# Branch outputs of a hybrid DeltaNet/mLSTM step: squares and gate functions moved to other stages, gating 512 wide

## The diff under test

- `gate_of(n)` names the projection tiles 40 to 55, the two gates. ScalarE applies Silu or Sigmoid to the finished tile in `ob`, GpSimd multiplies it by the channel gain before its store, so DRAM holds finished gates.
- The last two tiles of the projection are stored by SyncE, on a semaphore of their own; GpSimd's 86 others go as before. The transposition and store of the late vectors come one pair later.
- mLSTM: SyncE fetches the first step's tiles before the states, and loads both gates after the states. GpSimd raises `ready` before it clears `o_ml`, which gets a semaphore of its own. At the end of each step ScalarE takes the squares of one token tile of the DeltaNet output, with sums by head.
- Branch outputs: ScalarE takes the squares of mLSTM and scales mLSTM; VectorE scales DeltaNet tile by tile and multiplies transposed banks (512 columns) by the gate; the mLSTM latent tokens, which are reordered, stay at 128 columns. TensorE uses 8 banks instead of 6.

```diff
@@ -156,6 +156,15 @@
 VECTOR_PAIR = 21
+
+
+def gate_of(n):
+
+    if T_Z <= n < T_MO:
+        return ACT.Silu, V_DNG
+    if T_MO <= n < T_GA:
+        return ACT.Sigmoid, V_MLG + n - T_MO
+    return None
 HI_SLOTS = 3
@@ -341,6 +350,9 @@
                             load_mod(3 * p + 1 + MOD_AFTER.index(j))
+                for b in range(2):
+                    sp.wait_ge(s["out_made"], MADE * N_PAIRS - 1 + b)
+                    sp.dma_start(k.d_proj[N_TILES - 2 + b], ob[b][:]).then_inc(k.last_stored, 16)
@@ -350,9 +362,9 @@
                                      ).then_inc(s["h_high"], 1)
-                for n in range(N_TILES):
+                for n in range(N_TILES - 2):
                     p = (n - PAIR_TILE) // 2
-                    if p == VECTOR_PAIR + 2 and n % 2 == 0:
+                    if p == VECTOR_PAIR + 3 and n % 2 == 0:
                         pool.wait_ge(s["vec_copied"], 1)
@@ -365,6 +377,11 @@
                         pool.wait_ge(s["out_made"], MADE * p + 7)
+                    if gate_of(n):
+                        gain = k.chan[:, gate_of(n)[1]:gate_of(n)[1] + 1]
+                        pool.wait_ge(s["gated_out"], n - T_Z + 1)
+                        pool.tensor_tensor(ob[n % 2][:], ob[n % 2][:], gain.to_broadcast([P, T]), ALU.mult)
+                        pool.drain()
                     pool.dma_start(k.d_proj[n], ob[n % 2][:]).then_inc(stored[n % 2], 16)
@@ -686,10 +703,15 @@
                                        ).then_inc(s["p1_copied"], 1)
+                    if gate_of(na - 1):
+                        act.activation(ob[1][:], ob[1][:], gate_of(na - 1)[0]).then_inc(s["gated_out"], 1)
                     for j in range(7):
                             part_high(*divmod(m, 7))
+                        if j == T4 and gate_of(na):
+                            act.wait_ge(s["out_made"], MADE * p + 6)
+                            act.activation(ob[0][:], ob[0][:], gate_of(na)[0]).then_inc(s["gated_out"], 1)
                         if p == 0 and j == T1:
@@ -1045,8 +1067,7 @@
                 sp.wait_ge(k.rows_out, 16)
-                for b in range(2):
-                    sp.wait_ge(k.proj_stored[b], 16 * (N_TILES // 2))
+                sp.wait_ge(k.last_stored, 32)
                 sp.wait_ge(prompt_done, 4)
...
@@ -1376,20 +1399,25 @@
             def _(sp):
+                def fetch(d, tile):
+                    sp.dma_start(staged[d][:], k.d_proj.rearrange("m p t -> p m t")[
+                        :, T_MLQ:T_MLQ + 16, bass.ds(tile * P, P)]).then_inc(landed[d], 16)
+
+                for d in range(2):
+                    fetch(d, 0)
                 for d in range(2):
-                def load(step, tiles, _):
-                    for d in range(2):
-                        if not isinstance(step, int):
-
-                            bank[d]["A"].wait_filled(sp, step + -1, "NP3")
-                        sp.dma_start(staged[d][:], k.d_proj.rearrange("m p t -> p m t")[
-                            :, T_MLQ:T_MLQ + 16, bass.ds(tiles[d] * P, P)]).then_inc(landed[d], 16)
-                steps(sp, load)
+                for g, t0 in ((k.z_gate, T_Z), (k.mo_gate, T_MO)):
+                    sp.dma_start(g[:], k.d_proj[t0:t0 + 8].rearrange("m p t -> p m t")).then_inc(gates_in, 16)
+                with sp.Fori(0, TT - 1) as i:
+                    for d, tile in enumerate((i + 1, i * -1 + (TT - 1))):
+                        bank[d]["A"].wait_filled(sp, i, "NP3")
+                        fetch(d, tile)
+                sp.wait_ge(gates_in, 32)
                 sp.wait_ge(prompt_done, 1)
@@ -1405,8 +1433,9 @@
                     pool.memset(m[0][d][:], 0.0)
+                pool.drain().then_inc(s[0]["ready"], 1)
                 pool.memset(k.o_ml[:], 0.0)
-                pool.drain().then_inc(s[0]["ready"], 1)
+                pool.drain().then_inc(o_zeroed, 1)
@@ -1514,6 +1543,9 @@
                                            scale=inter[d][:, h:h + 1]).then_inc(bank[d][fq].emptied, 1)
+                    for h in range(H_DN):
+                        act.activation(square[:, h, :], col(k.o_dn[:], tiles[0], h * P, (h + 1) * P), ACT.Square,
+                                       accum_out=col(k.dn_ms[:], tiles[0], h, h + 1))
                 steps(act, body)
@@ -1575,6 +1607,8 @@
                         dve.drain()
+                        if x == 0:
+                            dve.wait_ge(o_zeroed, 1)
                         for h in range(4):
@@ -1599,90 +1633,86 @@
...
+        square = sb("ml_square", [P, TT, H_ML, DV_ML])
+        ml_ms = sb("ml_ms", [P, TT, H_ML])
+        dn_rs, ml_rs = sb("dn_rs", [P, TT, H_DN]), sb("ml_rs", [P, TT, H_ML])
+        dn_rooted, ml_rooted, ml_rs_made, dn_scaled, ml_scaled, turned, read = (k.sem("bo_" + n) for n in (
+            "dn_rooted", "ml_rooted", "ml_rs_made", "dn_scaled", "ml_scaled", "turned", "read"))
+        BANKS = 8
+
+        def bank(b, t, half):
+            return k.bank[(2 * TT * b + 2 * t + half) % BANKS]
+
+                act.activation(dn_rs[:], k.dn_ms[:], ACT.Sqrt, bias=k.eps, scale=1.0 / P).then_inc(dn_rooted, 1)
+                for t in range(TT):
+                    for h in range(H_ML):
+                        act.activation(square[:, t, h, :], k.o_ml[:, t, h * DV_ML:(h + 1) * DV_ML], ACT.Square,
+                                       accum_out=ml_ms[:, t, h:h + 1])
+                act.drain()
+                act.activation(ml_rs[:], ml_ms[:], ACT.Sqrt, bias=k.eps, scale=1.0 / DV_ML).then_inc(ml_rooted, 1)
+                act.wait_ge(ml_rs_made, 1)
+                for t in range(TT):
+                    for h in range(H_ML):
+                        v = k.o_ml[:, t, h * DV_ML:(h + 1) * DV_ML]
+                        op = act.activation(v, v, ACT.Copy, scale=ml_rs[:, t, h:h + 1])
+                    op.then_inc(ml_scaled, 1)
+                def scale_dn(t):
+                    v = k.o_dn[:, t, :].rearrange("p (h n) -> p h n", n=P)
+                    dve.tensor_tensor(v, v, per_head(dn_rs[:, t, :], P), ALU.mult).then_inc(dn_scaled, 1)
+
+                def gate(b, t):
+                    y, g = ((k.yaT, k.z_gate), (k.ybT, k.mo_gate))[b]
+                    for half in range(2):
+                        dve.wait_ge(turned, 2 * TT * b + 2 * t + half + 1)
+                        src, cs = h4(bank(b, t, half)[:]), slice(4 * half, 4 * half + 4)
+                        if b == 1 and t > 0:
+                            w0, wn = (t - 1) * (P // ROWS), P // ROWS
+                            for j in range(4):
+                                def raster(a):
+                                    return a[:, 4 * half + j, NP_TOK:T].rearrange("p (r c) -> p c r", r=ROWS)[
+                                        :, w0:w0 + wn, :]
+                                op = dve.tensor_tensor(raster(y), src[:, j, :].rearrange("p (c r) -> p c r", r=ROWS),
+                                                       raster(g), ALU.mult)
+                        else:
+                            tokens = slice(t * P, (t + 1) * P)
+                            op = dve.tensor_tensor(y[:, cs, tokens], src, g[:, cs, tokens], ALU.mult)
+                        op.then_inc(read, 1)
+
+                dve.wait_ge(dn_rooted, 1)
+                dve.reciprocal(dn_rs[:], dn_rs[:])
+                dve.drain()
+                scale_dn(0)
+                for t in range(TT):
+                    if t + 1 < TT:
+                        scale_dn(t + 1)
+                    gate(0, t)
+                    if t == 2:
+                        dve.wait_ge(ml_rooted, 1)
+                        dve.reciprocal(ml_rs[:], ml_rs[:])
+                        dve.drain().then_inc(ml_rs_made, 1)
+                for t in range(TT):
+                    gate(1, t)
+
+            @block.tensor
+            def _(pe):
+                for b, (o, scaled) in enumerate(((k.o_dn, dn_scaled), (k.o_ml, ml_scaled))):
+                        pe.wait_ge(scaled, t + 1)
+                            n = 2 * TT * b + 2 * t + half
+                            if n >= BANKS:
+                                pe.wait_ge(read, n - BANKS + 1)
+                                mm = pe.transpose(bank(b, t, half)[:, j * P:(j + 1) * P], o[:, t, c * P:(c + 1) * P],
@@ -2491,6 +2521,8 @@
+            k.z_gate, k.mo_gate = (sb(front, n, [P, 8, T]) for n in ("z_gate", "mo_gate"))
+            k.dn_ms = sb(front, "dn_ms", [P, TT, H_DN])
```

More of the change, by code:

```diff
@@ L268, in phase_front @@
                                    "b11_in", "b12_in", "b21_in", "b22_in", "t_sum", "part_high", "part_low",
-                                   "part_summed", "p1_copied", "out_made", "slot_in")}
-        k.rows_out = k.sem("rows_out")
+                                   "part_summed", "p1_copied", "out_made", "slot_in", "gated_out")}
+        k.rows_out, k.last_stored = k.sem("rows_out"), k.sem("last_stored")
         vec_rows = rows[:, 0:P]
@@ L512, in _ @@
```

(24 more changed lines are left out.)

## What the kernel has to compute

```python
# DeltaNet: 8 heads of 128; mLSTM: 4 heads of 256; both 640 x 1024
y_a = rmsnorm(o_dn, p['dn_onorm'][l]) * silu(dz)       # dz, mo: slices of proj = h @ w_in + b_in
y_b = rmsnorm(h_ml, p['ml_onorm'][l]) * sigmoid(mo)
y = sigmoid(ga) * (y_a @ p['w_up_a'][l]) + sigmoid(gb) * (y_b @ p['w_up_b'][l])
```

## Where the time went without the edit

| | |
|---|---|
| median of 3 runs | 3671.08 us (3667.51 to 3673.53) |
| profiled execution: own time, span | 3677.44 us, 3675.6 us |
| TensorE (PE) matmul busy | 3365.8 us (92%) |
| VectorE (DVE) busy | 2379.5 us (65%) |
| ScalarE (ACT) busy | 1749.4 us (48%) |
| GpSimd (POOL) busy | 305.6 us (8%) |
| branch-output stretch, 1916 to 1985 us | PE 16.86 us busy, DVE 59.15, ACT 16.65, granted PE clock 0.57 |
| first merge stretch after 2010 us, 2010 to 2060 us | PE 50.00 us busy, granted clock 1.00 |

### One profiled run, no edit

One profiled execution on the slowest core, in us unless ns is written; L12 is line 12 of the kernel. 1 busy time (PEld: TensorE's weight loads), 2 busy tenths in 40 slices (PEclk: granted clock), 3 DMA queues, 4 the chain that ended last, 5 costly groups with the idle time before them and its releaser, 6 DMA issues. The chain is left out here.

```text
span 3675.6 us, 49680 instructions
## 1 busy us (share of the span) xinstructions
PE 3365.8 (92%) x19747; PEld 2764.0 (75%) x19747; DVE 2379.5 (65%) x2580; ACT 1749.4 (48%) x2121; POOL 305.6 (8%) x320
## 2 busy tenths in 40 slices
PE   5899999999999997999665999996999999999994
PEld 0799998888888997889544998874666666666663
DVE  1577456655565664555577334466888888888886
ACT  2444223323323334655323223443777777777774
POOL 0000000000000003241100100000010010010001
PEclk8999999999999998999887999986999999999997
DMA  9322325566663322211342533575999999999997
GB/s 414 132 91 95 125 76 192 206 205 211 208 209 119 113 104 66 69 34 34 81 109 98 176 112 138 217 294 187 372 394 381 399 385 388 399 381 394 397 377 290
DMA packets 181120, 796.74 MB, mean 217 GB/s; under 512 B 17492, under 2 KB 75092, under 8 KB 101604
## 3 DMA queue, kind: packets, MB, share of 16 engines
q1 hardware_dynamic: 162772, 701.71, 51.4%
q0 software_dynamic: 17328, 87.63, 7.1%
q10 hardware_dynamic: 864, 5.27, 0.3%
HBM read 732.10 MB, written 62.46 MB: 216 GB/s over the span
## 5 line engine op out<-in xcount | busy, mean ns | idle before, releaser
L2390 DVE TENSOR_TENSOR expert_lo<-expert_ring,expert_hi 128x2048 fp32r<-128x2048 f32 x384 | 879.4, 2291 | 159.1 <-ACT expert_hi L2327 155.7
L2327 ACT ACTIVATE expert_hi<-expert_ring 128x2048 fp32r<-128x2048 f32 x384 | 735.9, 1917 | 251.2 <-PE bank L2274 228.5
L2272 PE MATMUL bank<-expert_hi,xeT_hi 128*80 128x512 f32 x1024 | 403.8, 394 | 1.2 <-DVE xeT_lo L2395 1.2
L2273 PE MATMUL bank<-expert_lo,xeT_hi 128*80 128x512 f32 x1024 | 402.0, 393 | 0.0
L2274 PE MATMUL bank<-expert_hi,xeT_lo 128*80 128x512 f32 x1024 | 399.2, 390 | 0.0
L451 PE MATMUL bank<-h_hi,part_hi 128*128 128x320 f32 x960 | 302.0, 315 | 6.7 <-DVE part_lo_b L829 3.7
L451 PE MATMUL bank<-h_lo,part_hi 128*128 128x320 f32 x960 | 298.9, 311 | 0.0
L658 ACT ACTIVATE part_hi<-part_x 128x1024 fp32r<-128x1024 f32 x120 | 127.4, 1062 | 247.5 <-PE bank L451 232.8
L1895 ACT ACTIVATE merge_w_hi<-merge_ring 128x2048 fp32r<-128x2048 f32 x48 | 92.0, 1916 | 308.3 <-PE bank L1821 161.5
L829 DVE TENSOR_TENSOR part_lo_x<-part_x,part_hi 128x1024 fp32r<-128x1024 f32 x120 | 147.1, 1226 | 141.1 <-ACT part_hi L658 133.6
L451 PE MATMUL bank<-s_hi,part_hi 128*128 128x320 f32 x720 | 226.7, 315 | 0.0
(11 more groups left out here) (387 smaller groups left out, 7377.9 us busy)
## 6 DMA issues: line engine op xcount, KB each, us to landing
expert_ring<-d_wgate SPq DMA_DIRECT2D x128, 1024.0 KB, 6.8
expert_ring<-d_wup_e SPq DMA_DIRECT2D x128, 1024.0 KB, 7.8
expert_ring<-d_wdown SPq DMA_DIRECT2D x128, 1024.0 KB, 10.4
mod_slot<-d_wmod SPq DMA_DIRECT2D x60, 1024.0 KB, 7.1
part_b<-d_win SPq DMA_DIRECT2D x90, 512.0 KB, 3.6
front_ring<-d_wmod SPq DMA_DIRECT2D x36, 1024.0 KB, 8.1
merge_ring<-d_wout SPq DMA_DIRECT2D x32, 1024.0 KB, 4.9
front_ring<-d_win SPq DMA_DIRECT2D x29, 1024.0 KB, 4.8
```

The costliest lines, as they stand in the source:

```text
L2272: pe.matmul(out[0:CAP, :], a_hi, hi, start=first, stop=False)
L2273: pe.matmul(out[0:CAP, :], a_hi, lo, start=False, stop=False)
L2327: act.activation(w_hi[n % NSPLIT][:], w[:, n % NSLOT].rearrange("p (k n) -> p k n", n=HALF), ACT.Copy).then_inc(s["we_high"], 1)
L2390: dve.tensor_tensor(w_lo[n % NSPLIT][:], w[:, n % NSLOT].rearrange("p (k n) -> p k n", n=HALF), w_hi[n % NSPLIT][:].bitcast(F32), ALU.subt ...
```

## Forecast, written ahead of the run

The prediction took the branch outputs as one VectorE chain of 57.6 us ahead of the merge's barrier; 3671 - 27.5 (that phase) - 5.5 (mLSTM's opening) = 3638 us, 8 times in 10 between 3627 and 3650.

## Measured

The kernel now needs 1.3% less time.

The changed kernel takes 3622.73 us (median of 4 runs, 3617.72 to 3629.41), the kernel before 3672.31 us (4 runs beside it, 3667.51 to 3675.54): ratio 0.9865, 95% interval 0.9849 to 0.9880. That is 49.6 us less, against 33 us predicted, and 4 us outside the predicted range. The two profiled executions lie further apart than the medians, 3675.6 and 3620.5 us of span, 55.1 us.

| stretch | before, us | after, us | difference |
|---|---|---|---|
| start to the end of pair 6 of the projection | 758.59 | 756.45 | -2.1 |
| pairs 7 to 19 (the gate tiles are finished in 7 to 14) | 372.08 | 381.27 | +9.2 |
| pairs 20 to 22 (late vectors) | 85.57 | 75.65 | -9.9 |
| pairs 23 to 29 | 171.26 | 171.45 | +0.2 |
| from there to DeltaNet's first instruction | 12.50 | 4.84 | -7.7 |

A forecast was written before the change was run, and what follows sets the result against it.

The forecast's parts named there:

- Squares, scaling and gating: Branch outputs, between mLSTM and merge: VectorE's chain of 57.6 us shrinks to a stage of 30 us, saving 27.5 us.
- The opening of mLSTM: Start of mLSTM: TensorE's 13.34 us wait for first tiles; fetched first, they come some 6 us earlier, counted as 5.5 us.
- The last stores by SyncE move nothing.: End of the projection: storing the last tiles by SyncE was given no gain in the sum.
- The added work has room.: Projection and mLSTM: ScalarE's 232.8 us wait covers about 13 us of gate functions; squares, below 4 us per step, also fit.
- The way to end slower: Projection: gate functions delay ScalarE's next weight part; 2.5 us at each of 16 tiles loses 40 us, giving 3678 us; slower 0.02.

## Looking back

### Why the prediction was too small

The time fell because the phase of the branch outputs, one chain on VectorE in front of a barrier, shrank from 57.9 to 25.1 us; with the squares put back on VectorE alone it grew again by 20.8 us and the kernel took 3647.11 us instead of 3622.73. That much was foreseen. The forecast of 3638 us (33 us less) nevertheless missed 3622.73 (49.6 us less), since two gains that were called nothing or not seen are worth 17.6 us together and the main term came out 5.4 us larger, while one cost that was called nothing is worth 5 us for certain and 9 us at most. The size of the miss is thus a sum of misses both ways.

- *Squares, scaling and gating: 27.5 us.* The mechanism was right, the size too small: 32.9 us. The new phase was put at 30 us and took 25.1. The 3 us that VectorE was to wait for the squares didn't come: its waits from its first instruction in the phase to its last come to 0.2 us. ScalarE's 20 squares and 20 scalings were put at 17 to 19 us and took 16.2 (0.40 us from one to the next, as each read of the sum lies under the next square), and the mLSTM gating was put at 12 us and took 10.2. VectorE's scaling and gating of DeltaNet were put at 12 us and took 12.5. Besides the squares' 20.8 us, the width of 512 brings 2.1 us (measured by gating 128 columns at a time: 27.2 us for the phase), and the remaining 10 us are, by the two traces, the scaling of mLSTM by ScalarE, one pass of 5.49 us, and gatings with two operands instead of three: 128 columns cost 0.26 us with the gain in them, 0.20 us without. The gate functions, Silu and Sigmoid, left this phase too, and what that brought it wasn't measured. They took ScalarE 11.5 us here before (two passes of 4.47 us and two table loads of 1.28), and ScalarE is now in use from the phase's start for 19.1 of 25.1 us; an estimate from these is that the phase would have lasted some 30 us with them.
- *The opening of mLSTM, the first tiles fetched ahead of the states: 5.5 us.* Right: 5.0 us, and 5.2 us came back when the states were fetched first again.
- *"The last stores by SyncE move nothing."* This step failed. DeltaNet begins 7.7 us earlier after the projection's last pair. VectorE idled 8.48 us at that barrier before, 0.82 us after. The row that said so was in the profile of before: GpSimd issued its last store at 1391.86 us and its next instruction came at 1400.01. In between it was in the drain that stands ahead of the barrier, for 7.68 us. With SyncE storing last, from the last pair to DeltaNet took 4.84 us, and 4.86 us when the gate functions were left out as well; with GpSimd storing last it took 12.50 us in the kernel before and 8.45 us in the changed one, where the drain lasted 3.62 us. GpSimd's multiplications of the gate tiles, each with a drain of its own, make the later drain shorter (7.18 us without them, 2.67 us with them); whether the multiplication or its drain does it wasn't separated. The Trainium skill, "DMA: Bandwidth & Descriptors", section "SWDGE vs HWDGE vs iDMA", says that GpSimd's transfers are prepared by software on its own cores and SyncE's by dedicated hardware with a faster setup. The direction agrees: behind its last store SyncE's drain took 0.12 us in the changed kernel, and in landing time the two differ by only 0.2 us (2.4 and 2.2 us).
- *The late vectors.* The prediction didn't speak of them, and they are worth 9.9 us. In the projection, whose tiles are made in pairs, TensorE transposed a few vectors that VectorE made in the same pair, waited 7.45 us for them and then ran at a granted clock of 0.50 for some 5 us. One pair later it waits for nothing. With the transposition and store put back one pair earlier, and nothing else, the kernel took 3637.35 us.
- *"The added work has room."* Failed for the gate functions. The prediction set 13 us of work against 232.8 us of ScalarE's idle time, but what counts is when the output buffer comes free: the next pair may not write it before its store has landed. At the first gate tile GpSimd's drain behind its multiplication took 5.62 us and the store 7.4 us to land, ScalarE waited 7.93 us for the buffer, and this pair of tiles took 33.90 us instead of 28.20 (28.70 us with the functions left out). At the later 15 tiles the drain took 2.41 us at most, ScalarE waited for no store, and no cost is shown: the 12 pairs behind took 347.4 us with the functions and 348.1 without. The pairs with gate tiles and those behind took 9.2 us more than before in the profile; 4.5 of them came back with the functions left out, the rest is open. The median fell by 7.1 us with the functions left out, within overlapping intervals. The squares in mLSTM had room: the phase is 5.0 us shorter, its opening alone accounts for 4.7 (TensorE's first mask product stood 14.2 us after the phase's start and stands 9.5 us after it now), and the phase took no less time (155.65 us against 155.02) with the squares gone from it.
- *The way to end slower,* 2.5 us lost at each of the 16 gate tiles, named the right place, but the price isn't one by the tile: the first one lost 5.2 us, twice that, and the others nothing that shows.

Taking the trace's parts that belong to the change, -9.9, -7.7, -5.0, -32.9 and +9.2 us are 46.3 us, against 49.6 us between the medians. The rest of the 55.1 us between the two profiles lies in stretches that the change doesn't touch, above all 6.5 us at the router. The 3.3 us between 46.3 and 49.6 are less than the spread of either kernel's four runs (11.7 and 8.0 us).

### What to carry to other kernels

Price a change part by part, also the parts that look like housekeeping: moving one wait by a pair and two stores to another queue gave a third of this gain, and both showed in the profile of before as a single idle time of over 7 us. A drain of GpSimd behind its stores holds up a barrier; give the last stores to another engine. Work moved into an engine's idle time is free only if the buffer that it works on has time as well; follow the buffer to its next writer, not the engine's busy share. Look at the first use apart from the rest: here it carried the whole cost that could be shown. A row sum with an activation on an idle ScalarE is a good trade for two VectorE passes in front of a barrier.

### What the runs showed of the hardware

- GpSimd's first drain after many stores is a long one. In the kernel before, where it issues 88 stores without a drain, the one at the end took 7.68 us. In the changed kernel the one behind the first gate multiplication took 5.62 us (the same in the five variants that have it), the later ones 1.42 to 2.41 us and the one at the phase's end 2.67 us; with the gate multiplications left out the last took 7.18 us. The first gate tile's store took 7.4 us to land, where 2.4 us is the median of the 86. What fills the long drain the trace doesn't show.
- GpSimd and VectorE slow each other down. The one that starts second is lengthened: GpSimd's multiplication of 640 columns took 1.24 us when it started first and 2.23 us when it started under a VectorE subtraction of two SBUF operands, and a subtraction that started under GpSimd's took 1.51 us instead of 1.23:

```profile
792.09 1.23 DVE L851 TENSOR_TENSOR part_lo_b<-part_b,part_hi 128x1024 fp32r<-128x1024 f32 x1
792.20 2.23 POOL L383 TENSOR_TENSOR out_rows<-out_rows,chan 128x640 f32<-128x640 f32 x1 [16.55 <-ACT out_rows L714]
...
799.03 1.24 POOL L383 TENSOR_TENSOR out_rows<-out_rows,chan 128x640 f32<-128x640 f32 x1 [3.38 <-ACT out_rows L707]
799.86 1.51 DVE L851 TENSOR_TENSOR part_lo_x<-part_x,part_hi 128x1024 fp32r<-128x1024 f32 x1 [2.96 <-ACT part_hi L675]
```

  The Trainium skill, "GPSIMD Engine Reference", section "1. Specifications", names contention with VectorE instructions that have two SBUF inputs; the trace agrees.
- The router's small products ran with a median of 374 ns in four profiles (from the first product to the last at a granted clock of 0.59 in the one of before) and of 263 to 280 ns in the four others (0.71 in the changed kernel's), with no tie to what was changed: 6.5 us that a comparison of two single profiles would credit to the wrong part.
